# V tiles between transposes, and zeros written over probabilities in place of mask products, in a two-layer hybrid encoder on eight cores

## The chip, the cores and the metric

One Trainium2 chip. The program runs on 8 of its cores, one batch element of (2048, 1024) on each, with no traffic between them. The time is the device time of the slowest core in microseconds (us). The execution that the profiler took is one run of its own, and the profile is of its slowest core, core 2.

## The reference, cut to what matters

Two layers; in each, of x (2048 x 1024):

```python
h = rms_norm(x, pre_g)
q, k, v, g_a, p_in, g_b, s_u, s_v, g_c = split(h @ w_in)
# attention: 4 heads, two maps of 64 dimensions each
mask = key_chunk[None, :] <= q_chunk[:, None]        # chunks of 64 positions
p = softmax(where(mask, q_m @ k_m.T / 8, -inf))      # m = 0, 1
o = (p[0] - lam * p[1]) @ v
y_a = rms_norm(o, subln_g) * (1 - lam_init)
y_b = multi_scale_pool(p_in)
y_c = spatial_gating(s_u, s_v)
branch = [(y * silu(g)) @ w_branch for y, g in zip((y_a, y_b, y_c), (g_a, g_b, g_c))]
merged = sum(sigmoid(h @ w_merge + b) * branch)
x = x + rms_norm(merged @ w_out, post_g)
```

lam is exp(sum(lq1 * lk1)) - exp(sum(lq2 * lk2)) + lam_init, one number for a layer.

## The kernel before

x lies in SBUF as 16 tiles of 128 positions (X). Each engine has its own program, written out by hand, and they meet in semaphores; a table (Banks) counts the uses of each of the 8 PSUM banks, so that an engine waits for "bank full" or "bank drained".

**From x to hT.** For tile t: ScalarE squares it and sums (x_squares, L558), GpSimd makes 1/rms in two small operations, the second a power (rsqrt, L990 and L993), VectorE scales (x_scaled, L723) into one of four buffers XS, TensorE transposes 8 blocks of 128 into one bank (tr, L271), ScalarE copies the bank to HT (tr_out, L563). x_scaled(t) needs tile t-4 transposed.

**V, GA, QK.** V is made tile by tile (v_tile, L258: 8 products of 128 x 512 per tile, hT stationary), copied out by VectorE (v_out, L746). GA comes by block of 512 positions (ga_block, L251), out through ScalarE's Silu (L574). Weights come in a ring of three slots by GpSimd's DMAs (load, L986), in the order of BLOCKS; a load waits for the last product of the block whose slot it takes.

In layer 0 TensorE takes four transposes, then four V tiles, four times over, then all of GA. In layer 1 tiles 0 to 7 have been transposed during the second half of the merge stage (one per c), 8 to 11 between the output products of the last four tiles (L522), 12 to 15 between V's first four tiles; then V 4 to 7, half of GA, V 8 to 15, the rest of GA. The output products fill two banks per tile; ScalarE squares them (L678), GpSimd makes 1/rms, VectorE scales them into OT (L944) and adds the upper half to X (L947), GpSimd the lower (L1005). x_squares and x_scaled of layer 1 run two tiles behind.

**Attention.** 160 items a layer (ITEMS: head h, block of 512 queries qb, tile of 128 keys kt, r = kt - 4 qb). Item g has two score products (scores, L359, one for each map on its own 64 rows), one Exp on ScalarE (L593) from PSUM to the buffer PTB[g % 4], and weighted products (weighted, L379, 130 columns each). TensorE's order for an even g is scores of g+2 and g+3, a background piece (half a QK unit, 4 products, L325, or the 4 transposes of a finished block, te_unit, L342), then weighted(g) and weighted(g+1). An item with r >= 0 lies on the diagonal: of its first 64 queries the upper 64 keys are masked. 64 items a layer do. There, two more products (L365) of 64 x 64 add -30000 to the scores ahead of the Exp:

```python
for m in range(2):
    rows = slice(64 * m, 64 * m + 64)
    ins = pe.matmul(out=PS[:, b0 + m, c0:c0 + 64], lhsT=M.MA[rows, :], rhs=M.MB[rows, :],
                    start=False, stop=True, skip_group_check=True)
```

When a block of queries is done (BLOCK_END), VectorE works it off in parts 0 to 6 (combine, L781 to L808), spread over the following items by COMBINE. Part 5 gives the sums of squares OSS (L803), GpSimd makes the power (L1035, L1038), part 6 (L808) writes ONB, which te_unit transposes.

GpSimd's program in attention is a loop over the 16 blocks: a load ahead of blocks 2, 6, 10 and 14, then the wait for OSS and the two operations.

**The start.** SP issues x's 16 loads in a row (L1113), ScalarE those of PREG and LAMV; ScalarE's first operation is the Exp of the lambda sums. GpSimd issues V's load at once, GA's ahead of x_rstd(4), QK0's ahead of x_rstd(9), and the masks MA and MB behind the last.

## Time and profile before

| What | Value |
|---|---|
| Time, median of 3 runs | 1510.9 us (1510.76 to 1513.08) |
| The profiled execution's own time | 1510.77 us |
| Span of its slowest core (core 2) | 1509.7 us |
| Spans of the cores | 1508.5, 1498.2, 1509.7, 1499.8, 1498.8, 1509.0, 1507.8, 1498.6 us |
| Granted TensorE clock, mean of each core | 0.983 to 0.988 |
| Busy, core 2: TensorE, weight load, VectorE, ScalarE, GpSimd | 93%, 46%, 48%, 43%, 32% |
| TensorE busy from 165 to 210 us (attention) | 40.74 of 45 us |
| Chain of waits | TensorE 77%, VectorE 6%, issue 6%, GpSimd 4%, DMA 3%, ScalarE 3% |
| Load of one 1 MB weight block, issue to landing (median of 14) | 11.0 us |

The span runs from the first to the last instruction of a core; about 1 us lies around it. The chain of waits follows the work that ended last back to the start; time that is not on it can be saved without effect. A granted clock of 1.00 is 2.4 GHz, 0.50 is 1.2 GHz.

### The profile page before, as it was taken

Reading aid. Unit: us, or ns where it says so; the run is one execution under the profiler, and the core shown is the slowest. Engines: PE = TensorE matmul, PEld = TensorE weight load, DVE = VectorE, ACT = ScalarE, POOL = GpSimd, SP = SyncE. Lnnn points to the kernel's source line nnn. Section 1 sums busy time; section 2 is a strip of 40 time slices with the busy share of each in tenths; the row PEclk is TensorE's granted clock in tenths of the full one; section 3 lists DMA queues with packets and bytes.
Section 4 is the critical chain, followed back from the end, with each engine's and each line's share of the span. In section 5 each row is a group of like instructions: output and inputs, shape, how many; then the busy total and the mean of one; then the engine's idle time right before and its main releaser. Section 6 shows DMA issues by size and latency. Waiting matters only on the chain.

```text
span 1509.7 us, 25812 instructions; the slowest of 8 cores (1498.2 to 1509.7 us)
## 1 busy us (share of the span) xinstructions
PE 1398.8 (93%) x8736; PEld 698.0 (46%) x8736; DVE 717.4 (48%) x1089; ACT 653.9 (43%) x920; POOL 484.3 (32%) x554
## 2 busy tenths in 40 slices
PE   2698998889999999999979998898999999999997
PEld 1344555544444444444434455554444444444443
DVE  2414656775853224433362256656867322262225
ACT  3535777745433222333342477666443322232222
POOL 2301011114643334533460011101454433452335
PEclk9899999999999999999989999999999999999999
DMA  9411111111234354533503211102033143465442
GB/s 241 90 22 15 15 30 29 20 31 17 40 63 78 63 86 65 93 65 68 79 13 51 29 16 30 17 14 50 1 57 63 32 83 76 60 162 104 81 70 112
DMA packets 43422, 88.05 MB, mean 58 GB/s; under 512 B 2464, under 2 KB 33696, under 8 KB 39200
## 3 DMA queue, kind: packets, MB, share of 16 engines
q0 software_dynamic: 36816, 65.62, 26.9%
q1 hardware_dynamic: 6192, 19.99, 3.8%
q8 instruction: 75, 1.23, 0.3%
q10 hardware_dynamic: 288, 0.79, 0.2%
q14 instruction: 51, 0.42, 0.1%
HBM read 143.62 MB, written 8.39 MB: 101 GB/s over the span
## 4 chain that ended last, share of the span: by engine, by line
PE 77%; DVE 6%; issue 6%; POOL 4%; DMA 3%; ACT 3%; DVEq 0%; POOLq 0%; ACTq 0%
PE PS L483 21%; PE PS L251 17%; PE PS L501 10%; PE PS L258 8%; PE PS L325 7%; PE PS L379 6%; PE PS L359 4%; PE PS L522 2%; ACT PTB L593 2%; DMA RING<-w_in_p 2%; DMA RING<-w_c 2%; DVE OT L944 1%; POOL X L1005 1%; POOL ST L993 1%; POOL ST L990 1%
## 5 line engine op out<-in xcount | busy, mean ns | idle before, releaser
L483 PE MATMUL PS<-HT,RING 128*128 128x512 bf16 x1536 | 344.7, 381 | 5.1 <-DMA RING<-w_c 5.1
L593 ACT ACTIVATE PTB<-PS 128x1024 bf16<-128x1024 f32 (+1 forms) x320 | 267.7, 894 | 108.5 <-PE PS L359 72.5
L926 DVE TENSOR_TENSOR M<-PS,GT 128x512 f32<-128x512 f32 x192 | 132.5, 691 | 332.5 <-PE PS L501 234.8
L251 PE MATMUL PS<-HT,RING 128*128 128x512 bf16 x1280 | 286.2, 380 | 4.3 <-DVE YA L774 4.3
L665 ACT ACTIVATE GT<-PS,VPP 128x512 bf16<-128x512 f32 x192 | 131.4, 687 | 326.7 <-PE PS L483 326.6
L483 PEld LDWEIGHTS PS<-HT,RING 128*128 128x128 bf16 x1536 | 150.5, 98 | 186.6 <-issue 9.2
L251 PEld LDWEIGHTS PS<-HT,RING 128*128 128x128 bf16 x1280 | 123.9, 98 | 149.3 <-issue 6.8
L1076 POOL TENSOR_TENSOR M<-M 128x512 f32<-128x512 f32 x64 | 80.8, 1263 | 251.4 <-DVE M L926 251.4
L379 PE MATMUL PS<-VA,PTB 128*128 128x130 bf16 x2176 | 152.0, 222 | 0.3 <-DVE OS L781 0.3
L379 PEld LDWEIGHTS PS<-VA,PTB 128*128 128x128 bf16 x2176 | 136.0, 99 | 31.2 <-issue 5.0
L325 PE MATMUL PS<-HT,RING 128*128 128x512 bf16 x512 | 130.9, 383 | 8.0 <-DVE YA L774 8.0
L258 PE MATMUL PS<-RING,HT 128*128 128x512 bf16 x512 | 120.9, 399 | 7.6 <-DMA RING<-w_in_p 7.6
L1035 POOL TENSOR_SCALAR OR<-OSS 128x4 f32<-128x4 f32 x32 | 6.2, 193 | 355.1 <-DVE OSS L803 355.1
L522 PE MATMUL PS<-RING,MG 128*128 128x512 bf16 x512 | 114.5, 385 | 0.0
L359 PE MATMUL PS<-QK 64*128 64x512 bf16 (+3 forms) x640 | 98.0, 354 | 17.7 <-ACT PTB L593 15.6
L769 DVE CAST QK<-PS 128x512 bf16<-128x512 f32 x64 | 44.2, 691 | 139.0 <-PE PS L325 139.0
L1084 POOL TENSOR_TENSOR MG<-M 128x512 bf16<-128x512 f32 x64 | 81.1, 1267 | 65.0 <-DVE M L926 65.0
L258 PEld LDWEIGHTS PS<-RING,HT 128*128 128x128 bf16 x512 | 52.1, 103 | 72.3 <-issue 18.7
L522 PEld LDWEIGHTS PS<-RING,MG 128*128 128x128 bf16 x512 | 50.6, 99 | 61.3 <-issue 3.9
L325 PEld LDWEIGHTS PS<-HT,RING 128*128 128x128 bf16 x512 | 41.1, 97 | 69.5 <-issue 33.3
L678 ACT ACTIVATE GT<-PS 128x1024 bf16<-128x1024 f32 x32 | 32.8, 1024 | 88.2 <-PE PS L522 88.2
L723 DVE SCALAR_TENSOR_TENSOR YB<-X,ST,PREG 128x1024 bf16<-128x1024 f32 x32 | 40.8, 1281 | 59.7 <-POOL ST L993 59.7
(99 smaller groups left out, 1511.3 us busy)
## 6 DMA issues: line engine op xcount, KB each, us to landing
RING<-w_c POOLq DMA_DIRECT2D x32, 1152.0 KB, 9.7
RING<-w_in_p POOLq DMA_DIRECT2D x14, 1024.0 KB, 11.0
X<-x SPq DMA_DIRECT2D x16, 512.0 KB, 22.6
RING<-w_out_p POOLq DMA_DIRECT2D x8, 1024.0 KB, 9.5
y<-X SPq DMA_DIRECT2D x16, 512.0 KB, 2.8
RING<-w_in_p POOLq DMA_DIRECT2D x8, 512.0 KB, 6.5
...
```

What stands on the lines that cost most here:

```text
L251: ins = pe.matmul(out=PS[:, b, :], lhsT=W[:, k, col0:col0 + 128], rhs=HT[:, k, tb * 512:(tb + 1) * 512], start=(k == 0), stop=(k == 7))
L258: ins = pe.matmul(out=PS[:, b, :], lhsT=HT[:, k, t * 128:(t + 1) * 128], rhs=W[:, k, :], start=(k == 0), stop=(k == 7))
L325: ins = pe.matmul(out=PS[:, b, :], lhsT=holder[h][:, k, col0:col0 + 128], rhs=HT[:, k, tb * 512:(tb + 1) * 512], start=(k == 0), stop=(k = ...
L359: ins = pe.matmul(out=PS[:, b0 + m, c0:512], lhsT=M.QK[rows, h % 2, 1, kt * 128:(kt + 1) * 128], rhs=M.QK[rows, h % 2, 0, qb * 512 + c0:(q ...
L379: ins = pe.matmul(out=PS[:, b, c:c + 130], lhsT=M.PTB[:, g % 4, m, j * 128:(j + 1) * 128], rhs=M.VA[:, kt, h, 0:130], start=first, stop=(r ...
L483: ins = pe.matmul(out=PS[:, b, :], lhsT=W[:, (n * 8 + k) * 128:(n * 8 + k + 1) * 128], rhs=HT[:, k, tb * 512:(tb + 1) * 512], start=(k == ...
L501: ins = pe.matmul(out=PS[:, b, :], lhsT=W[:, o:o + 128], rhs=Ys[n][:, k, tb * 512:(tb + 1) * 512], start=(k == 0), stop=(k == 3))
L522: ins = pe.matmul(out=PS[:, b, :], lhsT=M.MG[:, k, tl * 128:(tl + 1) * 128], rhs=Wo[hc][:, k, :], start=(k == 0), stop=(k == 7))
L593: drain(act.activation(out=M.PTB[:, g % 4, :, c0:512], in_=PS[:, b - 1:b + 1, c0:512], func=AF.Exp, scale=0.125), b)
L665: drain(act.activation(out=M.GT[:, n, :], in_=PS[:, b, :], func=AF.Sigmoid, bias=pp(l, n * 8 + c)), b)
L926: drain(dve.tensor_tensor(out=(M.M0, M.M1, M.M1)[n][:], in0=PS[:, b, :], in1=M.GT[:, n, :], op=ALU.mult), b)
L1084: pool.tensor_tensor(out=M.MG[:, c, tbl * 512:(tbl + 1) * 512], in0=M.M0[:], in1=M.M1[:], op=ALU.add).then_inc(S.mg, 1)
```

## The change

- **Layer 0's order.** TensorE transposes tiles 0, 1, 2, then runs V(t) and the transpose of t+3 by turns. V's banks are t % 6 instead of 2 + t % 4. VectorE's x_scaled(t) is preceded by v_out(t-5).
- **Layer 1's order.** Output products run without transposes; VectorE scales tiles 8 to 11 behind output tiles 12 to 15, tiles 12 to 15 ahead of v_out(0) to v_out(3). TensorE transposes tiles 8 to 15 behind V(1) to V(8); all of GA follows V. ScalarE's squares of tiles 8 to 15 go to JUNK.
- **The start's DMAs.** SP waits for x's tile 2 to land before it issues tile 5. LAMV is loaded by SP behind the last x_scaled of layer 0, the lambda sums and their Exp come behind V and GA. GpSimd loads GA behind x_rstd(11), QK0 behind x_rstd(15).
- **Masks.** The products, MA, MB and their loads go. GpSimd writes zeros over the masked 64 x 64 corner of both maps in PTB behind the Exp; weighted(g) of a diagonal item waits for that. GpSimd's loop goes over the items, with the powers one item behind part 5, and loads at LOAD_AT (items 17, 57, 97, 137).

```diff
+DIAGONAL = [g for g, (h, qb, kt, r) in enumerate(ITEMS) if r >= 0]
+POWERS = [[] for _ in COMBINE]
+for _g, _parts in enumerate(COMBINE):
+    for _n, _part in _parts:
+        if _part == 5:
+            POWERS[_g + 1].append(_n)
+LOAD_AT = []
+for _g in range(0, len(ITEMS), 2):
+    if any(_b[0] == "QK" and _b[2] == 7 and _b[3] == 4 for _b in BACKGROUND[_g]):
+        LOAD_AT.append(next(_i for _i in range(_g + 3, len(ITEMS)) if ITEMS[_i][3] < -1))
...
@@ pe_program
-            proj_tm(held["V"], t, ("V", l, t), 2 + t % 4)
+            proj_tm(held["V"], t, ("V", l, t), t % 6)
...
         if l == 0:
-            for tb in range(4):
-                for t in range(4 * tb, 4 * tb + 4):
-                    tr(l, t, 6 + t % 2)
-                for t in range(4 * tb, 4 * tb + 4):
-                    v_tile(t)
+            for t in range(3):
+                tr(l, t, 6 + t % 2)
+            for t in range(NT):
+                v_tile(t)
+                if t + 3 < NT:
+                    tr(l, t + 3, 6 + (t + 3) % 2)
             for tb in range(4):
                 ga_block(tb)
         else:
-            for t in range(4):
-                v_tile(t)
-                tr(l, 12 + t, 6 + t % 2)
-            for t in range(4, 8):
-                v_tile(t)
-            ga_block(0)
-            ga_block(1)
-            for t in range(8, 16):
-                v_tile(t)
-            ga_block(2)
-            ga_block(3)
+            for t in range(NT):
+                v_tile(t)
+                if 1 <= t <= 8:
+                    tr(l, t + 7, 6 + t % 2)
+            for tb in range(4):
+                ga_block(tb)
...
-                                start=True, stop=(r < 0), skip_group_check=True)
-            if r >= 0:
-                for m in range(2):
...
-                    ins = pe.matmul(out=PS[:, b0 + m, c0:c0 + 64], lhsT=M.MA[rows, :], rhs=M.MB[rows, :],
...
+                                start=True, stop=True, skip_group_check=True)
             filled(ins, ("S", l, g))
...
-            wait_drained(("S", l, g))
+            if r >= 0:
+                pe.wait_ge(S.masked, 64 * l + DIAGONAL.index(g) + 1)
+            else:
+                wait_drained(("S", l, g))
...
                 pe.wait_ge(S.mg, 32 * l + 16 * hf + 15 + tl // 4)
-                if hf == 1 and l + 1 < L and tl >= 4:
-                    tr(l + 1, t - 4, rr % 8)
-                    rr += 2
@@ act_program
-        if l == 0:
+        if l == 0 or t >= 8:
             junk = M.JUNK
-            if t > 0:
-                act.wait_ge(S.ss, t)
+            if t > 8 * l:
+                act.wait_ge(S.ss, 16 * l + t)
+            if l > 0:
+                act.wait_ge(S.pss, 16 * (l - 1) + min(t + 3, 16))
...
-            for t in range(12, 16):
+            for t in range(8, 16):
                 tr_out(l, t)
...
+                if hf == 1 and l + 1 < L and tl >= 3:
+                    act.wait_ge(S.ss, 16 * (l + 1) + t - 2)
...
-                    if tl >= 4:
-                        tr_out(l + 1, t - 4)
@@ dve_program
-            for tb in range(4):
-                for t in range(4 * tb, 4 * tb + 4):
-                    x_scaled(l, t)
-                if tb > 0:
-                    for t in range(4 * tb - 4, 4 * tb):
-                        v_out(t)
-            for t in range(12, 16):
+            for t in range(NT):
+                if t >= 5:
+                    v_out(t - 5)
+                x_scaled(l, t)
+            for t in range(NT - 5, NT):
                 v_out(t)
+            lambda_sums()
         else:
             for t in range(16):
+                if t < 4:
+                    x_scaled(l, t + 12)
                 v_out(t)
...
-                if hf == 1 and l + 1 < L and tl >= 2:
-                    x_scaled(l + 1, t - 2)
-            if hf == 1 and l + 1 < L:
-                x_scaled(l + 1, 14)
-                x_scaled(l + 1, 15)
+                if hf == 1 and l + 1 < L and tl >= 4:
+                    x_scaled(l + 1, t - 4)
@@ pool_program
             for t in range(NT):
-                if t in (4, 9):
+                x_rstd(l, t)
+                if t in (11, 15):
                     load()
-                x_rstd(l, t)
-            pool.dma_start(out=M.MA[:], in_=M.mask_a_d).then_inc(S.mask, 16)
-            pool.dma_start(out=M.MB[:], in_=M.mask_b_d).then_inc(S.mask, 16)
...
-        for n in range(16):
-            if n in (2, 6, 10, 14):
-                load()
...
+        powers = 0
+        for g in range(len(COMBINE)):
+            if g < len(ITEMS) and ITEMS[g][3] >= 0:
+                c0 = 128 * ITEMS[g][3]
+                wait_drained(("S", l, g))
+                if powers > 0:
+                    pool.wait_ge(S.orstd, 16 * l + powers)
+                else:
+                    pool.wait_ge(S.xr, 16 * (l + 1))
+                pool.memset(M.PTB[64:128, g % 4, :, c0:c0 + 64], 0.0).then_inc(S.masked, 1)
+            for n in POWERS[g]:
+                pool.wait_ge(S.masked, 64 * l + sum(i <= g for i in DIAGONAL))
+                pool.wait_ge(S.oss, 16 * l + n + 1)
...
+                powers = n + 1
+            if g in LOAD_AT:
                 load()
@@ sp_program
     for t in range(NT):
+        if t == 5:
+            sp.wait_ge(S.x[2], 16)
         sp.dma_start(out=M.X[:, t, :], in_=M.x_d[t * 128:(t + 1) * 128, :]).then_inc(S.x[t], 16)
+    sp.wait_ge(S.xs, NT)
+    sp.dma_start(out=M.LAMV[:], in_=M.lam_d).then_inc(S.lamv, 16)
```

The two operations of a power stand in the new loop as in the old. MA, MB, their inputs and semaphore go; LAMV gets a place of its own in SBUF; the lambda code of VectorE and ScalarE is the same, moved.

## Rows read from the trace of the kernel before

**Rows 1.** The chain of waits, in order of time: start us, length us, what.

```profile
2.33 28.75 DMA RING<-w_in_p
```

**Rows 2.** TensorE's timeline, layer 0: start us, us, line, operation, count [idle before, releaser].

```profile
31.32 8.91 PE L258 MATMUL PS<-RING,HT 128*128 128x512 bf16 x32 [7.63 <-DMA RING<-w_in_p]
40.07 1.06 PE L271 MATMUL PS<-IDENT,YB 128*128 128x128 bf16 x16
...
45.59 1.01 PE L271 MATMUL PS<-IDENT,YB 128*128 128x128 bf16 x8 [3.06 <-DVE YB L723]
...
84.77 27.79 PE L251 MATMUL PS<-HT,RING 128*128 128x512 bf16 x128
```

**Rows 3.** The timeline of the other engines over one tile.

```profile
40.77 1.01 ACT L563 COPY HT<-PS 128x1024 bf16<-128x1024 bf16 x1 [14.49 <-PE PS L271]
...
43.33 0.55 POOL L993 TENSOR_TENSOR ST<-ST,NHALF 128x1 f32<-128x1 f32 x1
...
44.05 1.29 DVE L723 SCALAR_TENSOR_TENSOR YB<-X,ST,PREG 128x1024 bf16<-128x1024 f32 x1 [14.99 <-POOL ST L993]
```

**Rows 4.** TensorE's timeline at the border of the layers.

```profile
741.52 13.98 PE L522 MATMUL PS<-RING,MG 128*128 128x512 bf16 x64
...
785.84 0.89 PE L271 MATMUL PS<-IDENT,YB 128*128 128x128 bf16 x8 [2.73 <-DVE OT L944]
786.53 3.32 PE L258 MATMUL PS<-RING,HT 128*128 128x512 bf16 x8
...
790.14 1.89 PE L258 MATMUL PS<-RING,HT 128*128 128x512 bf16 x8
...
792.31 1.89 PE L258 MATMUL PS<-RING,HT 128*128 128x512 bf16 x8
...
842.83 7.07 PE L325 MATMUL PS<-HT,RING 128*128 128x512 bf16 x32
```

**Rows 5.** The timeline: a memset, and GpSimd's power beside TensorE in attention.

```profile
3.22 0.13 POOL L1009 MEMSET NHALF<- 128x16 f32 x1
...
148.64 1.01 POOL L1038 TENSOR_TENSOR OR<-OR,NHALF 128x4 f32<-128x4 f32 x1
...
149.16 0.96 PE L379 MATMUL PS<-VA,PTB 128*128 128x130 bf16 x14
...
291.68 0.97 PE L379 MATMUL PS<-VA,PTB 128*128 128x130 bf16 x14
...
292.81 1.01 POOL L1038 TENSOR_TENSOR OR<-OR,NHALF 128x4 f32<-128x4 f32 x1
...
294.93 0.38 PE L342 MATMUL PS<-IDENT,ONB 128*128 128x128 bf16 x4 [1.75 <-DVE ONB L808]
```

**Rows 6.** DMA queues in the first 130 us: packets, MB, share of 16 engines.

```profile
q0 software_dynamic: 5920, 4.01, 24.4%
q1 hardware_dynamic: 2736, 8.98, 21.3%
```

**Rows 7.** Window at V's start, layer 1: busy us by engine, PE clock, DMA.

```profile
790.00:796.00 6.00, 6.00 (x46) 3.29 (x44) 4.75 (x6) 3.04 (x3) 3.43 (x4) 1.00 0.95 150
```

**Rows 8.** VectorE's cadence behind the output products, and GpSimd's power beside a scaling.

```profile
751.36 1.41 DVE L944 SCALAR_TENSOR_TENSOR OT<-PS,ST,POSTG 128x512 f32<-128x512 f32 x2 [0.99 <-POOL ST L993]
...
755.07 1.41 DVE L944 SCALAR_TENSOR_TENSOR OT<-PS,ST,POSTG 128x512 f32<-128x512 f32 x2 [0.99 <-POOL ST L993]
...
757.98 1.41 POOL L993 TENSOR_TENSOR ST<-ST,NHALF 128x1 f32<-128x1 f32 x1
```

**Rows 9.** TensorE in attention: score pairs with mask products and without.

```profile
131.19 0.39 PE L359 MATMUL PS<-QK 64*128 64x512 bf16 x2
...
131.73 1.04 PE L325 MATMUL PS<-HT,RING 128*128 128x512 bf16 x4
...
135.70 0.61 PE L359 MATMUL PS<-QK 64*128 64x512 bf16 x4
136.24 1.04 PE L325 MATMUL PS<-HT,RING 128*128 128x512 bf16 x4
```

More of the change, by code:

```diff
@@ L155, in build @@
         M.XS = M.YB[:, :, 0:D]
-        with tmp("LAMV", [128, L, 4, 64], F32) as M.LAMV:
-            pass
         with tmp("PIN", [128, 2, NP], F32) as M.PIN, tmp("WA", [128, NP], F32) as M.WA, \
@@ L184, in build @@
     S = Mem()
-    S.vpp, S.rcnt, S.ident, S.mask = sem("vpp_in"), sem("rcnt_in"), sem("ident_in"), sem("mask_in")
+    S.vpp, S.rcnt, S.ident = sem("vpp_in"), sem("rcnt_in"), sem("ident_in")
     S.x = [sem(f"x_in{t}") for t in range(NT)]
@@ L203, in build @@
     S.nhalf, S.oms, S.orstd = sem("minus_half_set"), sem("o_mean_squares"), sem("o_rstd")
+    S.masked = sem("p_masked")
     S.sv, S.sr = sem("sgu_variances"), sem("sgu_rstd")
@@ L565, in act_program @@
     act.dma_start(out=M.PREG[:], in_=M.pre_g_d[:, 0, :]).then_inc(S.preg, 16)
-    act.dma_start(out=M.LAMV[:], in_=M.lam_d).then_inc(S.lamv, 16)
     act.wait_ge(S.vpp, 16)
-    act.wait_ge(S.lam, 4)
-    act.activation(out=M.ST[:, 4:8], in_=M.ST[:, 0:4], func=AF.Exp).then_inc(S.lam_exp, 1)
     for l in range(L):
@@ L581, in act_program @@
             tr_out(l, 15)
-            for tb in range(4):
-                ga_block(tb)
         else:
-            for t in range(12, 16):
+            for t in range(8, 16):
                 tr_out(l, t)
-            for tb in range(4):
-                ga_block(tb)
+        for tb in range(4):
+            ga_block(tb)
+        if l == 0:
+            act.wait_ge(S.lam, 4)
+            act.activation(out=M.ST[:, 4:8], in_=M.ST[:, 0:4], func=AF.Exp).then_inc(S.lam_exp, 1)
         for g, (h, qb, kt, r) in enumerate(ITEMS):
@@ L724, in x_scaled, with lambda_sums, lambdas @@
                                  op0=ALU.mult, op1=ALU.mult).then_inc(S.xs, 1)
-    dve.wait_ge(S.lamv, 16)
-    for l in range(L):
-        if l > 0:
-            dve.wait_ge(S.lam, 2 * l)
-        for j in range(2):
-            dve.scalar_tensor_tensor(out=M.JL[:, j, :], in0=M.LAMV[:, l, 2 * j, :], scalar=1.0,
-                                     in1=M.LAMV[:, l, 2 * j + 1, :], op0=ALU.mult, op1=ALU.mult,
-                                     accum_out=ST[:, 2 * l + j:2 * l + j + 1]).then_inc(S.lam, 1)
-    dve.wait_ge(S.lam_exp, 1)
-    dve.tensor_tensor(out=ST[:, 14:16], in0=ST[:, 5:8:2], in1=ST[:, 4:8:2], op=ALU.subtract).then_inc(S.lam, 1)
-    dve.wait_ge(S.lam, 5)
-    for l in range(L):
-        dve.tensor_scalar(out=ST[:, 14 + l:15 + l], in0=ST[:, 14 + l:15 + l], scalar1=-(0.8 - 0.6 * math.exp(-0.3 * l)),
-                          scalar2=None, op0=ALU.add).then_inc(S.lam, 1)
+    def lambda_sums():
+        dve.wait_ge(S.lamv, 16)
+        for l in range(L):
+            if l > 0:
+                dve.wait_ge(S.lam, 2 * l)
+            for j in range(2):
+                dve.scalar_tensor_tensor(out=M.JL[:, j, :], in0=M.LAMV[:, l, 2 * j, :], scalar=1.0,
+                                         in1=M.LAMV[:, l, 2 * j + 1, :], op0=ALU.mult, op1=ALU.mult,
+                                         accum_out=ST[:, 2 * l + j:2 * l + j + 1]).then_inc(S.lam, 1)
+    def lambdas():
+        dve.wait_ge(S.lam_exp, 1)
+        dve.tensor_tensor(out=ST[:, 14:16], in0=ST[:, 5:8:2], in1=ST[:, 4:8:2], op=ALU.subtract).then_inc(S.lam, 1)
+        dve.wait_ge(S.lam, 5)
+        for l in range(L):
+            dve.tensor_scalar(out=ST[:, 14 + l:15 + l], in0=ST[:, 14 + l:15 + l], scalar1=-(0.8 - 0.6 * math.exp(-0.3 * l)),
+                              scalar2=None, op0=ALU.add).then_inc(S.lam, 1)
     dve.wait_ge(S.vpp, 16)
@@ L1182, in _prep_weights @@
         "ident": np.eye(128, dtype=f), "rcnt": rep(rc),
-        "mask_a": mask_a, "mask_b": mask_b,
     }
```

27 lines of the change are left out of this document (9 added, 18 removed).

## The prediction, made before the changed kernel ran

> **What bounds the kernel now.** I read the chain of waits first: TensorE holds 77% of it, so only its gaps and detours can be won. The first gap is V's weight load, 28.75 us from issue to landing [rows 1]. TensorE's order of time shows what follows in layer 0: the first V matmuls at 31.32, then rounds of four transposes and four V tiles, GA only at 84.77 [rows 2]. GA's 128 matmuls fill 27.8 us, 0.216 each start to start; V has as many, so 53.4 us hold 27.6 us of products. A round's last transpose waits 3.06 us for VectorE's scaled tile, and products after such a wait start at the half clock. The chain of one tile explains it: ScalarE copies a tile out at 40.77 and squares the next, GpSimd takes the power at 43.33, VectorE scales at 44.05 [rows 3], TensorE transposes at 45.59 [rows 2]. ScalarE's program puts squares(t) ahead of the copy of t-2, so with V's four tiles in between nothing runs ahead.
>
> At the border of the layers, output products run from 741.52, V at full flow from 790.14, the QK products start at 842.83: 101.3 us [rows 4]. Between lie 64 + 64 output products (27.6 us), V (27.6 us), GA (27.6 us) and eight transposes (0.44 us each, below).
>
> In attention TensorE is close to nine tenths busy (table); its short waits end with VectorE's chain and GpSimd's power, as the 1.75 us at 294.93 [rows 5].
>
> A run of this kernel can tell 0.2% (3 us) from no change.
>
> **Part 1, layer 0.** V(0) needs its weights and three transposed tiles. The tiles are no limit: TensorE had four behind it and stood idle for 7.63 us when the weights came [rows 2]. When do the weights land? Queue 0 spends 24.4% of a 130 us window on 4.01 MB, 7.9 us a MB; queue 1 21.3% on 8.98 MB, 3.1 us a MB [rows 6]. With both queues served in turn, each 0.5 MB tile of x passes with a ninth of V or so: V's 7.9 us, nine tiles at 1.6 and 2.4 for PREG and LAMV are 24.7 us of transfers, begun at about 3 us; with some latency that is the landing at 31.1 [rows 1]. SP's new wait (tile 5 issued only once tile 2 has landed) leaves tiles 3 and 4 queued meanwhile, so queue 1 never runs dry and V wins nothing; LAMV leaves ScalarE's queue, 256 KB or 0.8 us by queue 1's price. I take V at 30.4. Bounds: 31.3 (no gain), and 24 (x held back fully: 5 tiles, PREG and V are about 18 us of transfers from 3 us on, and some latency).
> The Trainium skill (DMA: Bandwidth & Descriptors, Queues, rings and completion order) says that each DMA engine goes round robin over the queues that have work, a packet at a time. By that rule too the number of tiles waiting behind is indifferent and V lands at 30; the trace agrees with a landing at 31.1, and with a queue held back for V the sum would be 6 us better.
>
> Then one V tile and one transposed tile alternate. This pattern is in the trace: V at 790.14, V at 792.31, 2.17 us a turn at the full clock, 1.00 over that stretch [rows 4, 7]; 1.73 of it are V's, 0.44 the transposes'. So from V(0) on: 16 x 1.73 + 13 x 0.44 = 33.4 us, plus the half clock at the start (the 32 products from 31.32 took 8.75 us start to start against 6.9: 1.9) and 0.4 for a slow first transpose: 35.7. V ends at 66.1, against 84.8: **18.7 us saved**. Cover: tile t+3 is transposed three turns after tile t, 6.5 us; its chain (transpose to copy, 40.07 to 40.77; copy to scaling, to 44.05; scaling to transpose, to 45.59) is 5.5 us [rows 2, 3]. One us is spare; if VectorE's copies of V and GpSimd's stalls eat it, a turn grows to 2.4, 3 us over the stage. GA's load now goes out after x_rstd(11), about 49, QK0's after x_rstd(15), about 57; at the table's 11 us for such a load they land by 60 and 68; GA is needed at 66, QK0 at 94. LAMV is loaded by SP behind the last scaling, its four sums and the Exp lie beside GA's 27.6 us and the QK products. MA, MB leave POOL's queue: nothing.
>
> **Part 2, the border.** The output products lose their four transposes, hence their waits for the scaled tiles. Their banks turn over four tiles, 13.8 us, and VectorE drains a tile each 3.7 to 4.6 us, so all eight run through: 741.52 + 27.6 = 769.2, V(0) and V(1) at once, to 772.6. Tile 8's transpose wants bank 7, which the last output tile fills; VectorE must have drained it. VectorE's cadence is 3.71 us (751.36 to 755.07); a scaling in the way makes it some 4.5, because GpSimd's power, 0.55 us alone [rows 3], took 1.41 beside the scaling, to 759.4 [rows 8]. From the third tile, 755.1: one of 3.7, one of 3.65, then three of 4.5: the last tile is drained at 776 + 1.4 = 777.5. So TensorE waits 4.9 us where the old program waited 2.7 (785.84), and pays the half clock once: 3.32 us for V's eight products against 1.89, with the slow transpose 2.0 us [rows 4]. End of GA: 769.2 + 27.6 + 8 x 0.44 + 4.9 + 2.0 + 27.6 = 834.8, against 842.8: **8.0 us saved**. Bounds: 13 (no wait at bank 7), 3 (VectorE and GpSimd get in each other's way over all eight tiles). The squares of tiles 8 to 15 write JUNK now and wait for the output squares; ScalarE has two squares of about 1.25 us each in a tile's 3.46. POOL's loads of GA and QK0 move with it from 787 to about 779, needed 25 us later.
>
> **Part 3, the masks.** 128 mask products a layer go. What they cost is read from starts: from a masked pair of scores to the next products: 131.19 to 131.73 is 0.54, less widths 0.22 and 0.16: 0.16 us. Without masks: 135.70 to 136.24, less 0.22 and 0.22: 0.10 [rows 9]. So 0.06 us a pair, 32 pairs: 1.9 us a layer; I keep half, since waits for ScalarE and VectorE swallow the rest: 1.0. Ends: 0 and 1.9.
>
> Added: 64 memsets a layer on GpSimd, each between an exp and its weighted products. No row shows one of this size; the small one over 16 columns took 0.13 us [rows 5]. With twice that for the work and 0.15 for each of two hops (the gap from a scaled tile's end, 45.34, to its transpose is 0.25) I put it at 0.5 to 0.6 us. The spare between exp and product is 1.4 us or more where QK products lie between. If a memset is held up as the power was (1.41 - 0.55 = 0.86), 1.4: just covered. I take nothing there.
> The Trainium skill (SBUF — State Buffer, Who interferes with whom) says that a VectorE instruction with two SBUF inputs holds up a GpSimd one that reads SBUF, not one that only writes. The 1.41 us fit; by the rule the memsets would escape and this bound shrink to 0.6 us.
>
> What is late instead: a power ahead of the memset in GpSimd's order. Item 20's memset stands behind block 1's power. The power began at 148.64, takes 1.0, the product started at 149.16: it now starts about 150.0, and a transposition wait behind it takes up a third. 0.5 us each, three such places. In head 3 no background covers: power from 292.81 to 293.82, product at 291.68, now 294.3; the 1.75 us wait at 294.93 absorbs most of it, 0.8 net [rows 5]. And 0.2 at the last items. Sum 2.5 us a layer, less 1.0: **3.0 us lost** over both. Bounds over both layers: 4 us won (the masks' 1.9 each, no new wait), 11 us lost (the eight places in full, 0.85 or 2.6, and nothing kept of the masks).
>
> **Sum.** 18.7 + 8.0 - 3.0 = 23.7 us off the profiled 1510.8 (span 1509.7; median of the runs 1510.9): 1487.1. All cores run the same program; the slow four differ from the others by waits for w_c that this leaves alone.
>
> **Rivals.**
> A, as above: 1487, 0.52.
> B, V's weights land at 24 because SP holds x back: 6 us more, 1481. For it: fewer tiles on queue 1. Against: turn taking. 0.13.
> C, the border gives little: VectorE's queue becomes the bound, V waits at bank 7 for 8 to 10 us: 1492. For it: the power's 1.41 us [rows 8]. 0.17.
> D, memsets cost a little everywhere, 0.1 us each on 128: 1500. 0.10.
> E, the alternation does not hold the full clock, 11 tiles at twice 1.73: 1506, still just faster. The 1.00 of [rows 7] speaks against. 0.03.
> F, **slower**: the memset is exposed at every diagonal item, because ScalarE's exp ends when its product is due and the two hops come on top, 0.35 us x 128 = 45: 1529. It decides from 27 / 128 = 0.21 us an item. For it: TensorE already waits for exps. Against: the spare of 1.4 us. 0.04.
> That the change does nothing (the weights bind V wherever it begins) fails since the 53 us after their landing are what shrinks; 0.01.
>
> **Numbers.** With every bound on one side it is 1510.8 - 25.1 - 13 - 4 = 1469, or 1510.8 - 14.8 - 3 + 11 = 1504 (layer 0: V at 24, or at 31.3 with slow turns). All of them seldom meet; 1475 to 1500 takes in A, B, C and D. Faster by over 0.2% are A to E, less 0.01 for E's edge: 0.94. Same: that edge and the case of no effect, 0.02. Slower: F, 0.04.
>
> **What would show it.** Layer 0: the first V at 30 to 31, turns of 2.17, GA at 66. A first V at 24 is B. Border: output products unbroken for 27.6 us, one wait ahead of tile 8's transpose, then turns; a wait of over 7 us is C. Attention: TensorE's waits with GpSimd's memset as releaser at items 20, 60, 100, 140 alone; if they stand at every diagonal item, D or F. Wrong altogether if attention grows by over 20 us.

## The result, and the profile after

The changed kernel takes 1490.7 us (median of 4 runs, 1490.0 to 1492.2) against 1510.8 us before (1510.0 to 1513.1, runs on the same chip): ratio 0.9866, 95% interval 0.9849 to 0.9883, 20.2 us faster. The forecast was 1487.1. The profiled execution took 1492.2 us, with a span of 1491.2 us on core 4. Some executions of these kernels, with the cores of a die at a lower granted clock, take 5 to 15% longer, and all times here leave them out.

First the chain of waits of the kernel after (start, length, what), which answers to [rows 1]: V's weights land 3.0 us sooner on the slowest core (core 4 now, core 2 then; the mean of the cores stands in the table below).

```profile
2.33 25.79 DMA RING<-w_in_p
```

TensorE's timeline in layer 0 (start, length, line, operation, count, idle before and who ended it), which answers to [rows 2]. L270 is V, L283 the transposes, L263 GA. The first turn runs at the half clock (3.57 us for eight products) and the second in part (2.40), then every turn takes 2.17 us, as [rows 4] had it for the border. GA starts at 64.57, where it was 84.77.

```profile
28.36 3.57 PE L270 MATMUL PS<-RING,HT 128*128 128x512 bf16 x8 [8.84 <-DMA RING<-w_in_p]
31.73 1.06 PE L283 MATMUL PS<-IDENT,YB 128*128 128x128 bf16 x8
32.59 2.40 PE L270 MATMUL PS<-RING,HT 128*128 128x512 bf16 x8
...
37.44 1.89 PE L270 MATMUL PS<-RING,HT 128*128 128x512 bf16 x8
39.17 0.61 PE L283 MATMUL PS<-IDENT,YB 128*128 128x128 bf16 x8
39.62 1.89 PE L270 MATMUL PS<-RING,HT 128*128 128x512 bf16 x8
...
59.17 5.34 PE L270 MATMUL PS<-RING,HT 128*128 128x512 bf16 x24
64.57 5.77 PE L263 MATMUL PS<-HT,RING 128*128 128x512 bf16 x26
```

The same view at the border, for [rows 4]: output products unbroken for 27.6 us, V(0) and V(1), then 5.51 us idle ahead of tile 8's transpose, because VectorE's scaling of the last output tile (L956) has not drained its bank. V(2) behind it again takes 3.62 us.

```profile
725.15 27.79 PE L526 MATMUL PS<-RING,MG 128*128 128x512 bf16 x126
752.78 3.62 PE L270 MATMUL PS<-RING,HT 128*128 128x512 bf16 x15
761.91 1.01 PE L283 MATMUL PS<-IDENT,YB 128*128 128x128 bf16 x8 [5.51 <-DVE OT L956]
762.71 3.62 PE L270 MATMUL PS<-RING,HT 128*128 128x512 bf16 x8
...
792.36 27.79 PE L263 MATMUL PS<-HT,RING 128*128 128x512 bf16 x126
```

In attention the timeline shows TensorE waiting for the zeros (L1047) in front of weighted products (L387) seven times a layer and in front of no other weighted product: 0.88, 0.90 and 0.86 us at items 20, 60 and 100, 0.45 at 48, 88 and 128 (one shown), 2.61 at item 140.

```profile
126.88 0.95 PE L387 MATMUL PS<-VA,PTB 128*128 128x130 bf16 x14 [0.88 <-POOL PTB L1047]
...
159.73 0.95 PE L387 MATMUL PS<-VA,PTB 128*128 128x130 bf16 x14 [0.45 <-POOL PTB L1047]
...
175.80 0.95 PE L387 MATMUL PS<-VA,PTB 128*128 128x130 bf16 x14 [0.90 <-POOL PTB L1047]
...
224.69 0.95 PE L387 MATMUL PS<-VA,PTB 128*128 128x130 bf16 x14 [0.86 <-POOL PTB L1047]
...
275.17 0.99 PE L387 MATMUL PS<-VA,PTB 128*128 128x130 bf16 x14 [2.61 <-POOL PTB L1047]
```

All engines around item 140 explain the last one. GpSimd takes its work in the order written: it waits 4.75 us for VectorE's sum of squares (L815), takes the power (L1054), and only then writes four items' zeros, although ScalarE's four Exps for them ran from 270.46 to 273.05. TensorE's product starts 0.34 us after the first zeros begin.

```profile
272.49 0.69 DVE L815 TENSOR_REDUCE OSS<-T 128x4 f32<-128x512 f32 x1
273.35 0.19 POOL L1051 TENSOR_SCALAR OR<-OSS 128x4 f32<-128x4 f32 x1 [4.75 <-DVE OSS L815]
273.69 1.02 POOL L1054 TENSOR_TENSOR OR<-OR,NHALF 128x4 f32<-128x4 f32 x1
274.83 0.65 POOL L1047 MEMSET PTB<- 64x128 bf16 x4
```

The zeros themselves are short. The view of their one line, minimum, median and maximum in ns:

```profile
L1047 POOL MEMSET PTB<- x128: 199/199/202, 100.7 to 1021.9; 64x128 bf16 x128
```

**Where the time went.** The table gives times in us, each the mean of the eight cores, read from the starts in each core's own TensorE timeline. The first two rows are points in time: the first V product and the first QK product. The others are lengths: attention from the first QK product to the first product of the pooling stage (the projection of p_in), the middle of layer 0, the border from the first output product of the second half to layer 1's first QK product, layer 1's attention, and the rest of layer 1.

| Stage | Before | After | Forecast of the difference |
|---|---|---|---|
| First V product at | 30.1 | 28.0 | -0.9 |
| First QK product at | 111.1 | 91.1 | -18.7 |
| Attention, layer 0 | 197.7 | 200.5 | +1.5 |
| Middle of layer 0 | 430.2 | 430.0 | 0 |
| Border | 101.0 | 94.3 | -8.0 |
| Attention, layer 1 | 197.8 | 202.7 | +1.5 |
| Rest | 466.0 | 465.6 | 0 |
| Span | 1503.8 | 1484.3 | -23.7 |

So the start gave 20.0, the border 6.7, and attention took back 7.7 of it. The mean span falls by 19.5.

For attention one more number is read for each run: how much the clock is short. It is the sum over the stage's windows of 4 us, 4 x (1 - granted clock), mean of the cores, and so at most the time that TensorE's work would have needed less at the full clock (where TensorE also waits meanwhile, it is less). Each fall of the clock to the half level in the stages below makes it 1.7 or 3.4 us. Around item 140 in layer 0 it is 1.7 on cores 2, 4 and 6 and 3.4 on the other five.

| Kernel | Attention, layer 0 | Clock short | Attention, layer 1 | Clock short |
|---|---|---|---|---|
| Before | 197.7 | 2.3 | 197.8 | 3.0 |
| After | 200.5 | 3.6 | 202.7 | 4.7 |
| 1, order alone | 195.2 | 0.9 | 197.5 | 2.6 |
| 3, no mask | 195.4 | 2.3 | 196.6 | 2.3 |
| 4, all powers late | 200.1 | 6.0 | 201.2 | 5.8 |
| 5, four powers late | 195.5 | 2.1 | 197.3 | 3.0 |
| 6, item 140's late | 198.8 | 2.3 | 200.6 | 3.2 |

### The profile page after: what moved, and what is told of

It reads as the page before. It is cut to its first block, busy times and chain, and to the rows that moved or that the text cites. A ratio compares the mean times of both kernels' runs of the same rounds, so it can differ in the third digit from the quotient of the medians.

```text
span 1491.2 us, 25583 instructions; the slowest of 8 cores (1477.9 to 1491.2 us)
## 1 busy us (share of the span) xinstructions
PE 1376.3 (92%) x8330; PEld 690.0 (46%) x8480; DVE 720.4 (48%) x1089; ACT 654.2 (44%) x919; POOL 506.8 (34%) x680
## 3 DMA queue, kind: packets, MB, share of 16 engines
q0 software_dynamic: 36528, 65.57, 28.7%
## 4 chain that ended last, share of the span: by engine, by line
PE 71%; DVE 8%; issue 8%; POOL 5%; DMA 4%; ACT 3%; DVEq 0%; POOLq 0%; ACTq 0%
PE PS L490 20%; PE PS L263 17%; PE PS L508 10%; PE PS L270 7%; PE PS L335 6%; PE PS L387 5%; PE PS L369 3%; ACT PTB L597 3%; DMA RING<-w_in_p 2%; DMA RING<-w_c 2%; DVE OT L956 2%; POOL X L1014 1%; PE PS L526 1%; POOL ST L1002 1%; POOL OR L1054 1%
## 5 line engine op out<-in xcount | busy, mean ns | idle before, releaser
L490 PE MATMUL PS<-HT,RING 128*128 128x512 bf16 x1505 | 342.3, 381 | 7.4 <-DMA RING<-w_c 5.8
L263 PE MATMUL PS<-HT,RING 128*128 128x512 bf16 x1251 | 281.4, 379 | 6.5 <-DVE YA L786 4.3
L263 PEld LDWEIGHTS PS<-HT,RING 128*128 128x128 bf16 x1280 | 123.6, 98 | 149.0 <-issue 5.9
L387 PE MATMUL PS<-VA,PTB 128*128 128x130 bf16 x2176 | 152.7, 223 | 13.2 <-POOL PTB L1047 13.2
L387 PEld LDWEIGHTS PS<-VA,PTB 128*128 128x128 bf16 x2176 | 136.1, 99 | 46.3 <-issue 23.0
L335 PE MATMUL PS<-HT,RING 128*128 128x512 bf16 x462 | 121.9, 384 | 13.1 <-DVE YA L786 7.9
L270 PE MATMUL PS<-RING,HT 128*128 128x512 bf16 x498 | 117.7, 389 | 9.6 <-DMA RING<-w_in_p 8.8
L526 PE MATMUL PS<-RING,MG 128*128 128x512 bf16 x502 | 110.3, 379 | 2.8 <-DMA RING<-w_out_p 2.4
L781 DVE CAST QK<-PS 128x512 bf16<-128x512 f32 x64 | 44.2, 691 | 127.0 <-PE PS L335 126.8
L270 PEld LDWEIGHTS PS<-RING,HT 128*128 128x128 bf16 x512 | 50.2, 100 | 66.5 <-issue 13.4
L1068 POOL TENSOR_TENSOR YB<-YB,TMPB 128x512 bf16<-128x512 bf16 x32 | 44.5, 1411 | 66.9 <-ACT TMPB L609 66.8
(97 smaller groups left out, 1492.1 us busy)
```

Of the source, the lines that this page charges most:

```text
L263: ins = pe.matmul(out=PS[:, b, :], lhsT=W[:, k, col0:col0 + 128], rhs=HT[:, k, tb * 512:(tb + 1) * 512], start=(k == 0), stop=(k == 7))
L270: ins = pe.matmul(out=PS[:, b, :], lhsT=HT[:, k, t * 128:(t + 1) * 128], rhs=W[:, k, :], start=(k == 0), stop=(k == 7))
L335: ins = pe.matmul(out=PS[:, b, :], lhsT=holder[h][:, k, col0:col0 + 128], rhs=HT[:, k, tb * 512:(tb + 1) * 512], start=(k == 0), stop=(k = ...
L387: ins = pe.matmul(out=PS[:, b, c:c + 130], lhsT=M.PTB[:, g % 4, m, j * 128:(j + 1) * 128], rhs=M.VA[:, kt, h, 0:130], start=first, stop=(r ...
L490: ins = pe.matmul(out=PS[:, b, :], lhsT=W[:, (n * 8 + k) * 128:(n * 8 + k + 1) * 128], rhs=HT[:, k, tb * 512:(tb + 1) * 512], start=(k == ...
L526: ins = pe.matmul(out=PS[:, b, :], lhsT=M.MG[:, k, tl * 128:(tl + 1) * 128], rhs=Wo[hc][:, k, :], start=(k == 0), stop=(k == 7))
```

## The experiments

Twelve kernels, in three batches; all ratios are to the kernel before in the same batch (medians 1510.4, 1510.7 and 1510.4 us). The kernel after is not in them; its 1490.7 stands beside a kernel before of 1510.8, so a difference to it carries some 0.4 us more of doubt.

**1. The order alone.** The change with TensorE's mask products kept and no zeros.

```diff
-                                start=True, stop=True, skip_group_check=True)
+                                start=True, stop=(r < 0), skip_group_check=True)
+            if r >= 0:
+                for m in range(2):
...
-                pool.memset(M.PTB[64:128, g % 4, :, c0:c0 + 64], 0.0).then_inc(S.masked, 1)
```

> The changed kernel with its new order of tiles and loads, but the masks as before: two mask products per diagonal item, no zeros on GpSimd (its powers and loads stay where the change put them). In the profile of the changed kernel the attention stretch (first QK product to first pooling product) is 200.8 us in layer 0 and 202.7 in layer 1, against 197.2 and 197.8 before, and 1.2 us of layer 0 is a table load that now comes earlier. Theory 1 (the zeros cost 9.7 us net over both layers): 1490.7 - 9.7 = 1481, layer 1's stretch back at 197.8. Rival (my forecast's 3 us, the rest of the longer stretches is something else in the new order): 1487 to 1488, layer 1's stretch stays at 201.

Measured 1481.4 us (1481.0 to 1482.0), ratio 0.9809 (0.9796 to 0.9821): theory 1. The order is worth 29.0 us and the masks' part of the change costs 9.3 of them. Attention is 195.2 and 197.5 us in the mean, 5.3 and 5.2 below the kernel after, and layer 0's is 2.5 below the kernel before: a gain that the sum did not have. ScalarE's timeline of the kernel before shows where it was. Attention began with a table load for Exp between the first scores and their Exp:

```profile
119.91 1.28 ACT L593 ACT_TABLE_LOAD   x1 [6.65 <-PE PS L365]
121.20 2.21 ACT L593 ACTIVATE PTB<-PS 128x1024 bf16<-128x1024 f32 x3
...
122.37 0.29 PE L359 MATMUL PS<-QK 64*128 64x256 bf16 x2 [2.36 <-ACT PTB L593]
```

and the windows of that stretch (busy time of TensorE, weight load, VectorE, ScalarE, GpSimd; then the granted clock and DMA) show the clock at 0.60 behind TensorE's wait of 2.36 us:

```profile
120.00:124.00 4.00, 1.26 (x13) 0.60 (x12) 0.27 (x1) 3.79 (x5) 0.00 (x0) 0.98 0.02 4
124.00:128.00 4.00, 4.00 (x24) 2.15 (x23) 0.56 (x1) 1.10 (x2) 0.00 (x0) 0.60 0.00 0
```

After the change the lambdas' Exp comes last of the start, and with it the table, under the QK products; the first wait is 1.11 us and the clock stays at 1.00:

```profile
92.86 1.28 ACT L592 ACT_TABLE_LOAD   x1
...
99.47 2.58 ACT L597 ACTIVATE PTB<-PS 128x1024 bf16<-128x1024 f32 x4 [5.12 <-PE PS L369]
...
100.64 0.29 PE L369 MATMUL PS<-QK 64*128 64x256 bf16 x2 [1.11 <-ACT PTB L597]
```

Layer 1 is the control: its table load stayed in place, and its attention gains only 0.3 us in this run (197.5 against 197.8). The clock fell behind the wait of 2.36 us on five of the eight cores before (all but 3, 5 and 6), which is 1.1 us in the mean; the other 0.4 of the 1.5 us that layer 0's clock gains are falls elsewhere. The load was not moved alone in any run, so its share is read from the trace and from this control.

The Trainium skill (ScalarE: Activation LUTs, What ACT_TABLE_LOAD costs) gives about 1283 ns for the load alone, and the trace agrees with its 1.28 us.

**2. The zeros alone.** The kernel before with the zeros and GpSimd's new loop.

```diff
-        for n in range(16):
...
+        for g in range(len(COMBINE)):
+            if g < len(ITEMS) and ITEMS[g][3] >= 0:
...
+                pool.memset(M.PTB[64:128, g % 4, :, c0:c0 + 64], 0.0).then_inc(S.masked, 1)
```

> The kernel before with only the masks changed: no mask products, zeros on GpSimd, powers and loads in the loop over items. Theory 1: 1510.8 + 9.7 = 1520.5, slower. Rival (3 us): 1514. If the two parts of the change help or harm each other, this and the run before do not add up to the whole change's 20 us.

Measured 1521.0 us, ratio 1.0068 (1.0055 to 1.0081), 10.6 us slower, as expected. With experiment 1 the parts add nearly: -29.0 + 10.6 = -18.4 against -20.2 measured. TensorE's waits for the zeros stand at the same items and have the same lengths (0.88, 0.45, 0.86, 0.45, 0.86, 0.45 us up to item 128).

**3. No mask at all.** The change without zeros and without products.

```diff
-                pool.memset(M.PTB[64:128, g % 4, :, c0:c0 + 64], 0.0).then_inc(S.masked, 1)
...
-                pe.wait_ge(S.masked, 64 * l + DIAGONAL.index(g) + 1)
+            wait_drained(("S", l, g))
```

> The changed kernel with no mask at all: no mask products and no zeros, so attention also weighs the masked keys. It tells the price of the mask products (against the order-only kernel) from the price of the zeros (against the changed kernel). By my forecast the products were worth 1.0 us a layer: 1481 - 2 = 1479. If their whole 1.9 us a layer is gained: 1477. If waits for ScalarE swallow it all: 1481, and TensorE's waits for ScalarE rise from 7.8 us a layer to about 10 as in the changed kernel (11.3).

This kernel leaves the mask out and so gives a different result; it serves for the time alone. Measured 1480.4 us (1479.6 to 1481.5), ratio 0.9802 (0.9790 to 0.9815). The mask products that the change removes were worth 1.0 us over both layers, hardly more than the scatter, and the zeros as placed cost 10.3.

**4. Powers behind the zeros at every late place.**

```diff
-            POWERS[_g + 1].append(_n)
+            POWERS[_g + (1, 3, 1, 4)[_n % 4]].append(_n)
```

> The changed kernel with GpSimd's powers of every second and fourth block put behind the zeros of the first two diagonal items (items 21 and 49 of head 0, and so on), where the change has them ahead. Seven waits of TensorE for GpSimd a layer (0.88, 0.45, 0.90, 0.45, 0.86, 0.45, 2.61: 6.6 us) are in the changed kernel's profile, all at these places. Theory 1 (this order is the cost): the 6.6 us go, but transposes that found their tile ready behind them wait again (2.7 us a layer before, 1.4 now), and the powers of the fourth blocks come 0.5 us later: net 3 to 4 us a layer, 1483 to 1485. Rival 2 (each set of zeros costs something on all 64 items): 1490, and the waits spread.

Measured 1492.1 us (1490.4 to 1496.2), ratio 0.9884 (0.9870 to 0.9899): no gain, although the waits for the zeros were gone. So the theory "it is the order of powers and zeros" fell in this form. The trace says what took their place. Where a fourth block ends, the power now comes too late for the normalized tile; that for its transposes; these for the cast of QK: TensorE idles, and on cores 3 and 4 the clock is short by 12 us in layer 0 (the others: 1.7 to 5.1). Windows of core 4, columns as above:

```profile
156.00:160.00 4.00, 3.96 (x45) 2.40 (x42) 1.70 (x4) 2.20 (x5) 1.95 (x6) 1.00 0.00 0
160.00:164.00 4.00, 1.26 (x14) 0.69 (x14) 3.89 (x9) 2.85 (x4) 0.00 (x0) 0.91 0.00 0
164.00:168.00 4.00, 3.89 (x22) 2.38 (x24) 2.05 (x4) 0.87 (x1) 1.20 (x2) 0.50 0.00 0
```

Attention of layer 0 is 197.6 to 199.5 us on the other cores and 204.6 and 204.8 on these two. The next experiment leaves those places alone.

**5. Powers late only where that has slack.**

```diff
-            POWERS[_g + 1].append(_n)
+            POWERS[_g + (1, 3, 1, 1)[_n % 4]].append(_n)
```

> The kernel after the change, with only the powers that stand ahead of the zeros of items 20, 60, 100 and 140 put behind the zeros of the first two diagonal items; the powers near items 48, 88 and 128 stay where they were. Theory 1: the order power before zeros costs where TensorE has nothing else to do, and moving all powers lost it again only because at the other places the power came late for the normalized tile and the projections behind it idled into a lower clock. Then the waits for GpSimd of 0.88, 0.90, 0.86 and 2.61 us go (5.25 us a layer; the three of 0.45 stay), the waits for the normalized tile stay at some 4 us a layer, and the time is 1486 us: 1490.7 less half of 2 x 5.25, since waits for exp and VectorE take up a part. Rival: the time that a wait for GpSimd takes is taken by the next wait anyway (for the exp or the normalized tile), the order is worth nothing here either, and the time stays within 2 us of 1490.7.

Measured 1480.5 us, ratio 0.9801 (0.9787 to 0.9814): 10.2 us gained, twice what theory 1 gave, and as fast as with no mask at all (1480.4). Attention falls by 5.0 and 5.4 us to 195.5 and 197.3. The waits of 0.45 us at items 48, 88 and 128 are still there and cost nothing that can be measured: they make 1.3 us a layer, and TensorE's waits for VectorE's parts (L781 and L786) are 2.7 us a layer shorter than with no mask. The groups of TensorE's waits in layer 0's attention (waiting line, releaser, us, times, longest), first after (core 1), then here (core 4):

```profile
PE PS L369 <- ACT PTB L597: 10.1, 31, 1.1
PE PS L387 <- POOL PTB L1047: 6.6, 7, 2.6
...
PE PS L352 <- DVE ONB L820: 1.4, 7, 0.2
```

```profile
PE PS L369 <- ACT PTB L597: 9.0, 28, 1.1
PE PS L352 <- DVE ONB L820: 4.2, 11, 1.8
...
PE PS L387 <- POOL PTB L1047: 1.3, 3, 0.5
```

The waits for the zeros fall by 5.3, three waits for an Exp go too (1.1), the waits for the normalized tile rise by 2.8: 3.6 us net. The clock is short by 1.5 us less in the mean. Together 5.1, of the 5.0 measured; in layer 1 the clock gives 1.7.

**6. One of these powers alone, item 140's.**

```diff
-            POWERS[_g + 1].append(_n)
+            POWERS[_g + (3 if _n == 13 else 1)].append(_n)
```

> The kernel after the change with the power ahead of item 140's zeros alone moved behind them. Theory 1: the wait of 2.61 us there is lost in full, since nothing behind it takes it up: 1490.7 - 2 x 2.6 = 1485.5, and attention falls from 200.8 and 202.7 to about 198 and 200 us. Rival (the prediction's working): the wait for the normalized tile behind item 140 takes up most of it, 0.8 us a layer stay: 1489.1.

Measured 1488.6 us in the median (1488.0 to 1491.7), ratio 0.9847 (0.9811 to 0.9883): near the rival's 1489.1, but the interval holds both cases, so the trace has to tell. TensorE's timeline of core 4:

```profile
270.75 0.97 PE L387 MATMUL PS<-VA,PTB 128*128 128x130 bf16 x14
271.65 0.60 PE L369 MATMUL PS<-QK 64*128 64x512 bf16 x4
274.09 0.38 PE L352 MATMUL PS<-IDENT,ONB 128*128 128x128 bf16 x4 [1.83 <-DVE ONB L820]
```

The wait of 2.61 us is gone, and 1.83 us stand at the next transposes: 0.8 net, the prediction's own working and this run's rival. Yet attention falls by 1.7 and 2.1 us in the mean, to 198.8 and 200.6. The rest goes with the clock, short by 1.3 and 1.5 us less (table): 2.1 and 2.3 together. Of the 3.8 us of both layers the median time shows 2.1; the middle of layer 0, which this edit leaves alone, was 1.1 us longer in the profiled run. In the windows of the kernel after (core 4) TensorE is busy for 1.14 of 4 us around item 140, and the clock is 0.58 behind it; on core 0 (second block) the same fall lasts longer:

```profile
272.00:276.00 4.00, 1.14 (x18) 0.93 (x16) 1.82 (x4) 1.05 (x3) 1.86 (x6) 0.99 1.12 145
276.00:280.00 4.00, 3.98 (x31) 1.94 (x29) 2.44 (x7) 2.98 (x4) 0.00 (x0) 0.58 0.50 81
280.00:284.00 4.00, 3.54 (x46) 2.34 (x43) 3.41 (x6) 3.96 (x5) 0.01 (x1) 1.00 0.01 2
```

```profile
272.00:276.00 4.00, 3.53 (x28) 2.53 (x28) 1.50 (x3) 1.22 (x2) 0.65 (x5) 0.50 0.94 153
```

From experiment 5 it follows that the places of items 20, 60 and 100 are worth the other 3.3 us of a layer (198.8 less 195.5, 200.6 less 197.3), 1.1 us each. TensorE's timeline of core 4 behind item 20 shows how 0.88 us of wait become more. In the kernel after, no wait for the normalized tile follows, but one for an Exp:

```profile
128.31 0.40 PE L352 MATMUL PS<-IDENT,ONB 128*128 128x128 bf16 x4
...
129.43 0.39 PE L369 MATMUL PS<-QK 64*128 64x512 bf16 x2 [0.38 <-ACT PTB L597]
```

In experiment 5, without the 0.88 us, it is the other way round:

```profile
126.35 0.38 PE L352 MATMUL PS<-IDENT,ONB 128*128 128x128 bf16 x4 [0.32 <-DVE ONB L820]
...
127.09 0.39 PE L369 MATMUL PS<-QK 64*128 64x512 bf16 x2
```

**7. The banks of layer 1's V.**

```diff
-            proj_tm(held["V"], t, ("V", l, t), t % 6)
+            proj_tm(held["V"], t, ("V", l, t), t % 6 + 2 * l)
...
-                    tr(l, t + 7, 6 + t % 2)
+                    tr(l, t + 7, (t + 1) % 2)
...
+                tr_out(l + 1, 8)
+                tr_out(l + 1, 9)
                 x_squares(l + 1, 15)
```

> The kernel after the change with the banks of layer 1's V tiles turned by two (V in t % 6 + 2, the transposes in (t + 1) % 2), so that no transposed tile wants the bank that the last output tile fills, and with ScalarE's copies of tiles 8 and 9 ahead of the last squares. Theory 1: the 5.51 us wait ahead of tile 8's transpose and the half clock behind it (two V tiles at 3.6 instead of 1.9) are what kept the border from the 88 us of its products; without them it goes from 95.0 to about 89 us and the time to 1485. Rival: VectorE is what the border is bound by (it drains the output tiles at 3.7 to 4.5 us each and V's tiles as well), so the wait only moves to a V tile whose bank an output tile still holds; the border stays over 93 us and the time within 2 us of 1490.7.

Measured 1484.6 us (1483.1 to 1486.1), ratio 0.9830 (0.9816 to 0.9843). The border is 88.2 to 88.4 us on all eight cores, 6.0 less in the mean: theory 1. The time falls by 6.1, as much as the border. VectorE was late for one bank, not too slow for the stage. Core 7's timeline at the same place, V from 751.38 on at the full clock:

```profile
751.38 3.62 PE L270 MATMUL PS<-RING,HT 128*128 128x512 bf16 x16
754.83 0.61 PE L283 MATMUL PS<-IDENT,YB 128*128 128x128 bf16 x8
755.28 1.89 PE L270 MATMUL PS<-RING,HT 128*128 128x512 bf16 x8
```

**8 to 10. What moves V's landing.** The first edit takes SP's wait away, the second adds 256 KB to ScalarE's queue, as much as the lambdas were, the third makes SP wait for V's weights instead of tile 2.

```diff
         if t == 5:
-            sp.wait_ge(S.x[2], 16)
```

> The kernel after the change without the wait of SP's queue, before it issues tile 5 of x, for tile 2 to have landed; nothing else differs. Theory 1 (the prediction's): the queues are served in turn, so the wait leaves enough tiles queued and wins nothing: the first V product starts as after the change, at 28.0 us in the mean of the eight cores (26.5 to 29.8), within 0.7 us. Rival: the wait is what brought V's weights 2.1 us forward; without it the first V product is back at 30.1 in the mean (28.9 to 31.3, as in the kernel before).

```diff
     act.dma_start(out=M.PREG[:], in_=M.pre_g_d[:, 0, :]).then_inc(S.preg, 16)
+    act.dma_start(out=M.LAMX[:], in_=M.lam_d[:].rearrange("p l j d -> p (l j d)")).then_inc(S.lamx, 16)
```

> The kernel after the change with one more transfer of 256 KB on ScalarE's queue behind the pre-gains, into memory that nothing reads: as much as the lambdas were there before. Theory 1: their leaving is what brought V's first product from 30.1 to 28.0 us in the mean of the eight cores; with the extra transfer it starts at 29.0 to 30.1. Rival: it is worth only what its bytes take among all (0.8 us), or nothing, and the mean stays at 28.0 to 28.8.

```diff
         if t == 5:
-            sp.wait_ge(S.x[2], 16)
+            sp.wait_ge(S.ring[0], 16)
```

> The kernel after the change with SP's queue holding tile 5 of x (and all behind it) until V's weights have landed, instead of until tile 2 has. Theory 1 (the case of the prediction in which x is held back in full): V's weights share the DMA engines with the tiles of x and land as soon as 5 tiles, the pre-gains and V itself have passed; the first V product starts at 23 to 24 in place of 28.0 us, the later tiles land in time for a turn of 2.17 us, and the time falls by 4 to 5 us to 1486. Rival 1: V's own queue bounds it, the first V product stays within 1 us of 28.0 and the time does not fall. Rival 2: V starts at 23 to 24, but tiles 5 and on are then late, TensorE waits for their transposes behind V tile 2 for 3 to 5 us, and the time stays within 2 us of 1490.7.

The first V product, mean of eight cores: 28.7 us without SP's wait (27.0 to 30.3), 29.9 with the extra 256 KB (28.1 to 32.0), 21.1 with x held back (19.5 to 22.4). After the change it was 28.0, and 28.0 to 28.6 (mean 28.2) over the seven profiled kernels that start alike (the kernel after and experiments 1 and 3 to 7). The first two were run once each (1491.7 and 1492.9 us). So the SP wait is worth 0.1 to 0.7 us, which is not settled; the lambdas are worth 1.3 to 1.9, which fits theory 1 and is more than their bytes (0.8). A rival was that GpSimd's load of GA, issued at 20.99 us before and at 47.68 after, had held V's weights up; experiment 9 leaves it little, since 29.9 with the lambdas' bytes alone nearly reaches the 30.1 of the kernel before. The held queue is theory 1 with more than it asked for: 1484.1 us, ratio 0.9827 (0.9813 to 0.9840), 6.6 us gained. No tile is late enough to undo it: from V(0) to GA 36.7 us instead of 35.6 in the mean. Core 7's timeline, to be laid beside that of the kernel after:

```profile
22.39 3.57 PE L270 MATMUL PS<-RING,HT 128*128 128x512 bf16 x8 [2.69 <-DMA RING<-w_in_p]
25.75 1.06 PE L283 MATMUL PS<-IDENT,YB 128*128 128x128 bf16 x8
26.61 2.41 PE L270 MATMUL PS<-RING,HT 128*128 128x512 bf16 x8
```

What lands beside V's weights sets when they land. The Trainium skill (DMA: Bandwidth & Descriptors, Queues, rings and completion order) has each DMA engine go round robin over the queues with work, so that a queue that is empty takes no turn; both runs agree, with 1.3 to 1.9 us for a third queue that has 256 KB more and 6.9 us for one that is held. ScalarE's transfers do have a queue of their own in the profile:

```profile
q10 hardware_dynamic: 288, 0.79, 2.2%
```

**11 and 12. The three gains together**, once with the zeros (edits of 5, 7 and 8), once with TensorE's products (1, 7 and 8).

> Three edits that each gained alone, together on the kernel after the change: the powers of items 20, 60, 100 and 140 behind the zeros (alone -10.1 us), layer 1's banks turned by two (alone -4.9), x held back until V's weights have landed (alone -6.6). Theory 1: they lie in three stages that do not touch (attention, border, layer 0's start), so they add: 1490.7 - 21.6 = 1469. Rival: part of each gain was the same waits of the slowest core for its neighbour's transfers, or a clock that falls elsewhere instead; then the sum comes to 1474 or more.

> The same as the kernel of the three edits together, but with TensorE's mask products in place of GpSimd's zeros (the order alone was 1481.8; less 4.9 and 6.6). Theory 1: zeros in the right order cost nothing and the mask products about 1.4 us over both layers, as the pair without any mask (1480.4) and with products (1481.8) had it: 1470.3, some 1.3 us above the kernel with zeros. Rival: the zeros, even in the right order, cost more than the products; then this one is the faster by over 1 us.

Measured 1467.8 us, ratio 0.9704 (0.9669 to 0.9739), with zeros, and 1469.4, ratio 0.9715 (0.9680 to 0.9750), with products. The gains add: 10.2, 6.1 and 6.6 alone, 22.9 us together (the two expectations reckon with 1485.8 for experiment 7 and 1481.8 for experiment 1, where the medians above are 1484.6 and 1481.4), to 42.6 below the kernel before. The zeros are ahead by 1.6 us (1467.1 to 1468.7 in five runs, against 1468.0 to 1470.3 in four), near the 1.3 expected; the ranges touch and the ratios' intervals overlap, so which mask is better is not settled. The stages on eight cores: QK at 85.9, attention 195.1, border 88.3, attention 197.3 with zeros.

## Why the prediction was right or wrong

The time (1487.1, range 1475 to 1500) was 3.6 us too low and its case A held. The parts were less exact than the sum: 23.7 us forecast, 19.5 in the mean of the spans, made of terms that missed by up to 6 us (the masks' part: 3.0 lost in the forecast, 9.3 in experiment 1) and partly made up for each other. That the sum came within 4 us is in part luck: V's weights landed some 1.2 us sooner than forecast, and the Exp's table gave 2.5 us for which the sum had no term.

**Layer 0's turns: right.** Turns of 2.17 us, 35.7 us from V(0) to GA (36.2 on core 4, 35.6 in the mean), no stall of the tiles' chain.

**V's start: mis-sized.** Forecast 30.4, measured 28.4 on core 4, and 28.0 against 30.1 in the mean. The step was "LAMV leaves ScalarE's queue, 256 KB or 0.8 us by queue 1's price"; experiment 9 puts it at 1.3 to 1.9. The lambdas had their own queue (q10, the pre-gains before them), which [rows 6] leave out, and there the price by queue 1's bytes was about half of what V lost. That SP's wait on tile 2 wins little held. Rival B's mechanism is real (experiment 10), but its 24 was too late a bound, and this SP wait does not set it off.

**The Exp of the lambdas: missed.** The prediction moved it "beside GA's 27.6 us" at no cost and did not ask what table ScalarE would then hold. Layer 0's attention gained 2.5 us in experiment 1: 1.25 of wait (2.36 to 1.11) and up to 1.5 of clock (2.3 to 0.9 short), of which 1.1 stood right behind this wait.

**The border: right in kind, 1.3 us short.** One wait, at the place named; 5.51 us for 4.9, and the half clock behind it, with small gaps, cost 2.7 us (761.91 to 792.36 less 14 x 1.73 and 8 x 0.44) instead of 2.0. The reading of the mechanism (VectorE's cadence and one bank) is confirmed by experiment 7.

**The mask products: half.** 1.0 us over both layers for 2.0.

**The zeros: the step that failed.** Place and length of the waits were forecast well: 0.85 and 2.6 us at items 20 and 140, measured 0.88 and 2.61, none at the plain diagonal items, the zeros short (0.20 us) and unmoved by VectorE. The Trainium skill (SBUF — State Buffer, Who interferes with whom) lets a GpSimd instruction that only writes escape VectorE's two-input ones; 199 to 202 ns over all 128 agree, and rivals D and F fall with it. What failed was the pass from a wait to its cost. "a transposition wait behind it takes up a third. 0.5 us each": the transposition wait did take up its third (0.32 of 0.88 at item 20; in the mean of the cores the waits of L352 are 1.0 us a layer lower in experiment 6, which has the three delays, than in 5, which has none). But the delay also brought a wait for an Exp, 0.38 us at item 20 (1.2 us a layer more in experiment 6 than in 5), for which the sum had no term, and a little clock, so each place cost 1.1. "0.8 net" at item 140 holds for the waits (2.61 less 1.83) but the place costs 1.9, since the clock fell behind it and the sum had nothing for that either. So 2.3 us a layer became 5.2, near the bound of 5.5 that the prediction named, and the three waits of 0.45 us that it had left out cost nothing.

What stays open: why the clock of experiment 4 fell for so long on two cores of eight (in layer 0 on 3 and 4, in layer 1 on 5 and 7) and not on the others, the share of SP's wait, how the 2.5 us of the Exp's table divide, and the same Exp load ahead of layer 1's attention, where the longest wait for an Exp is still 2.4 us; moving it was not tried.
